# First loads of three stages: prompt pages loaded inside the state-space stage, the first tile's statistics waiting for the tile alone, V signalled apart

## The chip, the cores and the metric

The kernel runs on one core of one Trainium2 chip. The core has five engines that run their own instruction queues and meet only at semaphores: TensorE (PE, matmuls, with PEld for its weight loads), VectorE (DVE), ScalarE (ACT), GpSimd (POOL) and SyncE (SP, which here only issues DMAs). DMAs issued by SP, by ACT and by POOL go to one queue each (q1, q10 and q0) and run on the same 16 DMA engines. Everything is fp32. The metric is device microseconds (us) of the core for one launch.

## The reference, cut to what matters

One decoder layer over 1024 prompt rows and 8 sample rows, each of width 1024. The parts that the change touches:

```python
hp = layer_norm(x_prompt, emb_ln_g, emb_ln_b)            # and hs for the 8 sample rows
z, xbc, dt, q, kc, vc, ks, vs, kw, vw, g = in_proj_split(hp, w_in[l])
y_ssd, h_new, c_new = ssd_mixer(z, xbc, dt, ...)         # state-space heads
# attention, branch 1: K and V rows squeezed block by block (64 rows) with a small MLP
blk = raw.reshape(bn, nc, CMP_BLOCK, NSA_KV_HEADS, HEAD_DIM) + pe[:, None, :]
hid = silu(einsum('bclhd,ldf->bchf', blk, w1) + b1)
kc  = einsum('bchf,fd->bchd', hid, w2) + b2
# branches 2 and 3: selected blocks and a sliding window
p = softmax(where(mask, q @ k.T, NEG)); o = p @ v
```

The MLP of the first branch runs over the prompt's own rows (16 blocks of 64) and over the cached rows of the 8 samples (8192 rows each, fetched through a page table, 128 rows to a page). After attention come the output projection, routing, 64 experts and a last layer norm, none of which the change touches.

## The kernel before

The kernel is a row of stages, each with its own buffers and its own program on every engine. All engines meet at a barrier between two stages, so an engine's first instruction of a stage cannot run before the slowest engine has left the stage before. Inside a stage the order on each engine is the order of the code; nothing reorders it. Only SP's, ACT's and POOL's DMAs run on after they are issued.

**project** (line 75 on; trace 0 to 412 us). Eight tiles of 128 prompt rows and one of 8 sample rows. Per tile DVE computes the layer norm: statistics (L172, L174), a power on POOL (L248, L250), subtract and scale (L178), times gain (L181), plus bias (L183). PE transposes the tile (L267), ACT copies it out of PSUM (L330), and PE multiplies it with the columns of w_in: K/V (pKV), q (pQ), the window's K/V and gates (pW), x/B/C (pX, L292), then transposes rotated heads (L301 to L306), then z (pZ). Before L301 PE waits until DVE has rotated q and k (`roped`, L213). DVE's loop does the layer norm of tile t+1 first and only then evacuates and rotates tile t. SP issues, in this order: the first tile of x (L118), gain and bias (L119, L120), the identity (L121), six small constants (L124 to L129), five pieces of w_in (L132), the next tile of x (L148). One semaphore counts all nine constants; DVE waits for the full count before its first layer norm (L167), PE before its first transpose (L261).

**ssd** (trace 413 to 536 us). The state-space scan in 8 chunks of 128 rows. SP loads constants, the first two chunks of silu(z) into zt0 and zt1 (L452, L453), the compress stage's first-layer weights w1 (4 MB, L458) and the samples' states h0 (8 loads, L460). Then it stores two small rows (L462, L464) and enters a loop: when DVE has used zt of chunk c (`gated`), it loads chunk c+2 into the same buffer (L469); when chunk c's y is ready, it stores it (L471). DVE multiplies chunk c by zt in L587, and for c of 2 or more also waits there until y of chunk c-2 has been stored, because it reuses that buffer.

**compress** (trace 536 to 823 us). PE multiplies w1 (as the stationary operand) with page data, 64 matmuls for K and 64 for V per group (L949, `layer1`), ACT applies silu (L1001), PE applies w2 (L961 to L975). Group by group: first the prompt's 8 pages with one page of position embedding (36 columns), then 16 groups of 32 cached pages (128 columns). Three buffers X hold pages. The prompt's pages go into the third one, X2: SP loads the position page (L919) and the first half of each block's channels (16 DMAs of 32 KB, L914), ACT the second half (16 more). PE waits for all 33. The source rows are read as runs of 32 floats (128 bytes). A cached group is loaded by three engines, 12 pages by SP, 12 by ACT, 8 by POOL (L906), with the addresses read from the page table; the third group can go into X2 only when the prompt's layer 1 has been through it.

**attend** (trace 823 us on). SP loads two diagonal masks, a window mask and four other constants (L1112), then V of both branches (two loads of 512 KB in rows of 512 bytes, L1114). All nine count on one semaphore, for which PE waits before its first matmul (L1153). From that one DVE builds a block-diagonal V (L1235), PE scores the compressed branch (L1198), and the long loop over tiles follows, in which PE reads `v_rows` for the first time (L1192).

Of the kernel before, what the change touches and what calls it, by code (L numbers as in the profile page):

```python
# [25 lines left out]
P = 128  # L26
# [48 lines left out]
def project(nc, k, d):  # L75

    with ExitStack() as ctx:
# [10 lines left out]
        w = sb("w_in_sb", [P, DC, D_IN])  # L88
# [16 lines left out]
        consts, x_loaded, x_taken = sem("consts"), sem("x_loaded"), sem("x_taken")  # L105
        stats_ready, rstd_ready, xn_ready, xn_stored = sem("stats_ready"), sem("rstd_ready"), sem("xn_ready"), sem("xn_stored")
# [10 lines left out]
        def _(sp):  # L117
# [6 lines left out]
            sp.dma_start(rope_c[:], d["rope_c"]).then_inc(consts, 16)  # L124
            sp.dma_start(rope_s[:], d["rope_s"]).then_inc(consts, 16)
            sp.dma_start(k.mask_le[:], d["mask_le"]).then_inc(consts, 16)
            sp.dma_start(k.ones[:], d["ones"]).then_inc(consts, 16)
            sp.dma_start(k.cw[:], d["conv_w"]).then_inc(consts, 16)
            sp.dma_start(k.cb[:], d["conv_b"]).then_inc(consts, 16)  # L129
# [32 lines left out]
        def _(v):  # L162
# [4 lines left out]
            v.wait_ge(consts, 16 * 9)  # L167

            def layer_norm(t, R):
# [12 lines left out]
                v.drain()  # L182
                nc.vector.tensor_tensor(xn[0:R, :], xn[0:R, :], bias[0:R, :], ALU.add).then_inc(xn_ready, 1)  # L183
# [46 lines left out]
            layer_norm(0, P)  # L230
# [27 lines left out]
        def _(pe):  # L258
            pe.sem_inc(hT_in_psum, 1)
            pe.sem_inc(heads_in_psum, 1)  # L260
            pe.wait_ge(consts, 16 * 9)  # L261

            def tile(t, R):
# [8 lines left out]
                def rows(out, c0, n):  # L272
                    for c in range(DC):
                        mm = nc.tensor.matmul(out[0:R, 0:n], hT[:, c, 0:R], w[:, c, c0:c0 + n],
                                              start=(c == 0), stop=(c == DC - 1))
# [14 lines left out]
                for ch in range(DC):  # L290
                    for c in range(DC):
                        mm = nc.tensor.matmul(pX[:, ch // 4, (ch % 4) * P:(ch % 4) * P + R],  # L292
                                              w[:, c, C_X + ch * P:C_X + (ch + 1) * P], hT[:, c, 0:R],
# [75 lines left out]
def alloc_xbc(nc, ctx, k):  # L369
# [4 lines left out]
    k.cw, k.cb = sb("conv_w_sb", [P, DC, 4]), sb("conv_b_sb", [P, DC])  # L374

# [11 lines left out]
def ssd(nc, k, d):  # L387

    with ExitStack() as ctx:
# [56 lines left out]
        def _(sp):  # L446
# [397 lines left out]
def compress(nc, k, d):  # L844
# [4 lines left out]
    with ExitStack() as ctx:  # L849
# [26 lines left out]
        pt_loaded = sem("pt_loaded")  # L876
        block = ctx.enter_context(nc.Block())
        PX = NB - 1
# [4 lines left out]
        prompt = X[PX][:].rearrange("p (g b k h c) -> p g b k h c", b=2, k=2, h=2, c=EC)  # L883
# [25 lines left out]
        def load_prompt(eng, s):  # L909

            rows = d["kv_cmp_prompt"].rearrange("(g b l) (k h s c) -> s l g b k h c", b=2, l=64, k=2, h=2, s=2)
            for g in range(NPP):
                for b in range(2):
                    eng.dma_start(prompt[s * 64:s * 64 + 64, g, b], rows[s, :, g, b]).then_inc(pages_loaded[PX], 16)  # L914
# [30 lines left out]
        def layer1(x, h, moving, n):  # L945
# [5 lines left out]
            mm.then_inc(pages_used[x], 1)  # L951

        @block.tensor
        def _(pe):
            pe.wait_ge(k.w1_loaded, 16)
            pe.wait_ge(pages_loaded[PX], PROMPT_DMAS)
            layer1(PX, 1, lambda c, kv: prompt[:, 0:NPP + 1, :, kv, :, c], 4 * (NPP + 1))
# [23 lines left out]
            def step(b, h, x, n, last):  # L981
                pe.wait_ge(pages_loaded[x], n * direct + direct + (PROMPT_DMAS if x == PX else 0))
                pe.wait_ge(pool_pages_loaded[x], n * pool + pool)
                pe.wait_ge(hid_ready[h], b + 1)
                layer1(x, h, lambda c, kv: cached[x][:, c, kv], 4 * GP)
# [7 lines left out]
        def _(act):  # L993
            act.sem_inc(hid_ready[0], 1)
            for x in range(NB - 1):
# [8 lines left out]
            load_prompt(act, 1)  # L1004
# [3 lines left out]
            act.wait_ge(pages_used[PX], 1)  # L1008
# [15 lines left out]
        def _(v):  # L1024
            v.wait_ge(consts, 64)
            v.wait_ge(pages_used[PX], 1)
# [23 lines left out]
def attend(nc, k, d):  # L1050


    with ExitStack() as ctx:
# [29 lines left out]
        consts = sem("att_consts")  # L1083
# [8 lines left out]
        NC_ = 9  # L1092
# [14 lines left out]
        def _(sp):  # L1107
# [5 lines left out]
            for v_sb, rows in zip(V, (d["kv_sel_prompt"], d["kv_win_all"][0:SEQ])):  # L1113
                sp.dma_start(v_sb[:], rows.rearrange("(t p) c -> p t c", p=P)[:, :, P:KV]).then_inc(consts, 16)  # L1114
# [36 lines left out]
        def _(pe):  # L1151
# [31 lines left out]
            def values(s, gr):  # L1183
                t, c, br = pairs[s]
# [1619 lines left out]
def build(nc, d, phases=99):  # L2804
    with ExitStack() as ctx:
# [3 lines left out]
        with ExitStack() as until_routed:  # L2809
            alloc_room(nc, until_routed, k)  # L2810
            with ExitStack() as kept:
                alloc_kept(nc, kept, k)
                with ExitStack() as early:
# [6 lines left out]
                k.of_compress = k.sems[len(k.of_project) + len(k.of_ssd):]  # L2820
                alloc_window(nc, kept, k)
# [25 lines left out]
```

## Time and profile before

| what | us |
|---|---|
| median of 3 runs (lowest, highest) | 2484.72 (2484.19, 2484.76) |
| the profiled execution, its time | 2485.38 |
| its span, first to last instruction | 2483.7 |
| PE busy in the span | 2240.5 (90%) |
| DVE, ACT, POOL busy | 797.3 (32%), 461.8 (19%), 398.9 (16%) |
| mean granted clock of PE | 0.932 of full |

The span is what the trace shows; the 1.7 us that the profiled execution took beyond it lie outside. PE is the busiest engine by far, so time is to be looked for where PE stands still, and in what released it. The view of waits lists for each engine which of its lines stood still, what ended that, and for how long; the timeline lists instructions in order of time with the idle time ahead of each in brackets; the view of windows gives busy time, granted clock and the DMA engines' share for chosen stretches. "SPq" is SP's queue of DMA-issuing instructions: its duration is how long the issue held SP, not how long the transfer took. The time from issue to landing stands in the view of DMA issues.

### The profile page before, as it was taken

What the parts mean: (1) busy time and instruction counts of PE and PEld (TensorE: products, weight loads), DVE (VectorE), ACT (ScalarE), POOL (GpSimd) and SP (SyncE); (2) the same over time, 40 slices, a digit from 0 to 9 for tenths busy, and PEclk for the clock granted to TensorE, in tenths of its full rate; (3) what the DMA queues carried; (4) which work ended last, traced back from release to release, by engine and by line L of the source; (5) the groups of instructions that cost most, each with busy time, mean ns of one, the idle gap of its engine ahead of it and who ended that gap; (6) DMA issues with size and microseconds to landing.
All of it is one profiled execution on the core that took longest, in us unless ns stands there. A gap on an engine that the chain in (4) does not pass through costs nothing. (4 is left out here: it accounts for less than half of the span.)

```text
span 2483.7 us, 37660 instructions
## 1 busy us (share of the span) xinstructions
PE 2240.5 (90%) x11523; PEld 1643.2 (66%) x11523; DVE 797.3 (32%) x2239; ACT 461.8 (19%) x1053; POOL 398.9 (16%) x631
## 2 busy tenths in 40 slices
PE   7999998949999599999887998969999999999990
PEld 4676755829999566777653543547777777777760
DVE  3434332640000244445423667611111111111115
ACT  1111112410000045544220110001111111111111
POOL 0000000222222043222100010012222222222212
PEclk9999996957999679999897999989999999999995
DMA  6111102257986610000404210069999999999984
GB/s 243 49 34 49 34 25 106 70 136 232 290 289 211 145 46 6 10 6 5 168 40 142 90 53 18 26 237 347 355 351 361 348 360 357 348 358 349 360 258 162
DMA packets 183740, 439.11 MB, mean 177 GB/s; under 512 B 49836, under 2 KB 119412, under 8 KB 157208
## 3 DMA queue, kind: packets, MB, share of 16 engines
q1 hardware_dynamic: 125616, 326.95, 35.5%
q0 software_dynamic: 26016, 85.16, 13.4%
q10 hardware_dynamic: 32000, 25.70, 3.3%
q8 instruction: 50, 0.82, 0.1%
q14 instruction: 58, 0.48, 0.1%
HBM read 383.02 MB, written 69.78 MB: 182 GB/s over the span
## 5 line engine op out<-in xcount | busy, mean ns | idle before, releaser
L949 PE MATMUL ph<-pages,weight_room 128*128 128x128 f32 (+1 forms) x2176 | 260.0, 284 | 21.9 <-DMA pages<-o_kv_cmp_prompt 21.9
L949 PEld LDWEIGHTS ph<-pages,weight_room 128*128 128x128 f32 x2176 | 258.4, 201 | 23.0 <-issue 22.6
L2480 PE MATMUL e_pG<-e_gate,e_xT 128*128 128x256 f32 x1072 | 244.8, 382 | 1.1 <-ACT e_xT L2520 1.1
L2480 PE MATMUL e_pG<-e_up,e_xT 128*128 128x256 f32 x1072 | 242.3, 379 | 0.0
L2494 PE MATMUL e_pY<-e_down,e_hT 128*128 128x512 f32 x536 | 241.2, 593 | 0.5 <-ACT e_hT L2537 0.5
L2480 PEld LDWEIGHTS e_pG<-e_up,e_xT 128*128 128x128 f32 x1072 | 203.7, 190 | 27.7
L2480 PEld LDWEIGHTS e_pG<-e_gate,e_xT 128*128 128x128 f32 x1072 | 200.5, 192 | 26.5 <-ACT e_xT L2520 1.6
L2434 POOL DMA_INDIRECT s_acc<-e_y,add_rows x67 | 106.4, 1587 | 572.4 <-ACT e_y L2554 566.7
L2566 DVE TENSOR_TENSOR e_h<-e_silu,e_pG 128x256 f32<-128x256 f32 x67 | 28.2, 421 | 436.2 <-ACT e_silu L2533 436.2
L2494 PEld LDWEIGHTS e_pY<-e_down,e_hT 128*128 128x128 f32 x536 | 96.8, 190 | 96.9 <-issue 96.8
L1192 PE MATMUL att_pO<-v_rows,probsT 128*128 128x128 f32 x1056 | 143.9, 281 | 0.0
L292 PEld LDWEIGHTS pX<-weight_room,w_in_sb 128*128 128x128 f32 x1152 | 139.8, 204 | 1.3 <-issue 0.5
L292 PE MATMUL pX<-weight_room,w_in_sb 128*128 128x128 f32 (+1 forms) x1152 | 139.9, 282 | 0.0
L1192 PEld LDWEIGHTS att_pO<-v_rows,probsT 128*128 128x128 f32 x1056 | 133.0, 198 | 0.0
L1963 PE MATMUL r_pO<-weight_room,mixT 128*128 128x512 f32 (+1 forms) x288 | 127.9, 603 | 2.4 <-ACTq L2085 2.4
L1139 POOL TENSOR_TENSOR inv_sum<-row_sum,minus_one 128x1 f32<-128x1 f32 x128 | 70.4, 550 | 259.0 <-ACTq L1326 257.4
L1324 ACT ACTIVATE probs<-probs,neg_max 128x640 f32<-128x640 f32 (+7 forms) x128 | 94.2, 736 | 64.7 <-DVEq L1253 64.6
L2533 ACT ACTIVATE e_silu<-e_pG 128x256 f32<-128x256 f32 x67 | 25.7, 384 | 403.2 <-PE e_pG L2480 403.2
L1963 PEld LDWEIGHTS r_pO<-weight_room,mixT 128*128 128x128 f32 (+1 forms) x288 | 51.8, 182 | 72.3 <-issue 69.2
L906 POOL DMA_DIRECT2D pages<-i_cache_kv_cmp x128 | 70.3, 549 | 178.8 <-issue 129.5
L1179 PEld LDWEIGHTS att_pT<-ident,probs 128*128 128x128 f32 x528 | 57.2, 142 | 55.1 <-issue 51.6
L1179 PE MATMUL att_pT<-ident,probs 128*128 128x128 f32 x528 | 87.7, 290 | 1.7 <-ACT probsT L1333 0.7
(499 smaller groups left out, 2777.5 us busy)
## 6 DMA issues: line engine op xcount, KB each, us to landing
e_gate<-i_exp_gate SPq DMA_DIRECT2D x67, 1024.0 KB, 6.8
e_up<-i_exp_up SPq DMA_DIRECT2D x67, 1024.0 KB, 8.8
e_down<-i_exp_down SPq DMA_DIRECT2D x67, 1024.0 KB, 8.2
pages<-i_cache_kv_cmp ACTq DMA_DIRECT2D x192, 128.0 KB, 6.3
pages<-i_cache_kv_cmp SPq DMA_DIRECT2D x192, 128.0 KB, 5.9
pages<-i_cache_kv_cmp POOLq DMA_DIRECT2D x128, 128.0 KB, 5.4
w_in_sb<-i_w_in SPq DMA_DIRECT2D x3, 2048.0 KB, 12.2
weight_room<-i_x SPq DMA_DIRECT2D x8, 512.0 KB
```

The costliest lines, as they stand in the source:

```text
L292: mm = nc.tensor.matmul(pX[:, ch // 4, (ch % 4) * P:(ch % 4) * P + R], w[:, c, C_X + ch * P:C_X + (ch + 1) * P], hT[:, c, 0:R], start=(c = ...
L906: eng.dma_start(X[x][:, at:at + KV], d["cache_kv_cmp"][bass.ds(page * PAGE, PAGE)]).then_inc(loaded[x], 16)
L949: mm = nc.tensor.matmul(ph[h][:, kv * P:kv * P + n], w1[:, kv, c], moving(c, kv), start=(c == 0), stop=(c == EC - 1))
L1139: nc.gpsimd.tensor_tensor(inv[:, at:at + 1], L[:, at:at + 1], minus_one[:], ALU.pow)
L1179: mm = nc.tensor.transpose(pT[:, i // 4, (i % 4) * P:(i % 4 + 1) * P], Sm[s % 2][gr][:, i * P:(i + 1) * P], k.ident[:])
L1192: mm = nc.tensor.matmul(pO[gr][:, 0:P], PT[gr][:, i], V[br][:, k0 + i], start=(i == 0), stop=(i == n - 1))
L1324: nc.scalar.activation(Sm[s % 2][gr][:, 0:n], Sm[s % 2][gr][:, 0:n], ACT.Exp, bias=nm[:, at:at + 1], scale=-1.0, accum_out=L[:, at:at + 1])
L1963: mm = nc.tensor.matmul(pO[0:R, n], mT[:, c, 0:R], k.w_out[:, c, n * 512:(n + 1) * 512], start=(c == 0), stop=(c == DC - 1))
L2434: g.indirect_dma_start(d["acc"], bass.IndirectOffsetOnAxis(add_rows[u][:], 0), ysb[u][:].rearrange("p a b -> p (a b)"), None, compute_op=A ...
L2480: mm = nc.tensor.matmul(pG[u][:, at:at + FE], xT[u][:, c], w[u][:, c], start=(c == 0), stop=(c == DC - 1))
L2494: mm = nc.tensor.matmul(pY[u][:, h], hT[u][:, f], wd[u][:, f, h * 512:(h + 1) * 512], start=(f == 0), stop=(f == 1))
L2566: nc.vector.tensor_tensor(hid[u][:], sg[u][:], pG[u][:, FE:2 * FE], ALU.mult).then_inc(h_ready, 1)
```

## The change

In **project**, SP issues the first two pieces of w_in right behind the identity, and the six small constants after them, on a semaphore of their own. DVE's first statistics wait for x alone; the wait for gain, bias and identity moves to the multiplication by gain, and the wait for the six others behind the first layer norm. The 288 columns for the window's K/V and the gates are loaded into a new buffer `prompt_pages`, which has just that size.

In **ssd**, SP issues the 33 loads of the prompt's pages into `prompt_pages` (free by then) right behind the loads of h0. In **compress** these loads are gone from SP and from ACT; PE waits for the new semaphore. All three buffers X are free for cached pages from the start. In **attend**, the two loads of V count on a semaphore of their own, for which PE waits at its first use of V.

```diff
+        w = sb("w_in_sb", [P, DC, D_IN - WG])
+        w_wg = k.prompt_pages[:].rearrange("p (c n) -> p c n", c=DC)
...
             for n, (a, b) in enumerate(((C_KV, C_WG), (C_Q, C_KV), (C_WG, C_Z), (C_X, D_IN), (C_Z, C_X))):
-                sp.dma_start(w[:, :, a:b], w_dram[:, :, a:b]).then_inc(w_in_loaded[n], 16)
+                sp.dma_start(weights(a, b), w_dram[:, :, a:b]).then_inc(w_in_loaded[n], 16)
+                if n == 1:
+                    sp.dma_start(rope_c[:], d["rope_c"]).then_inc(more_consts, 16)
...
+                    sp.dma_start(k.cb[:], d["conv_b"]).then_inc(more_consts, 16)
...
-            v.wait_ge(consts, 16 * 9)
...
+                if first:
+                    v.wait_ge(consts, 16 * 3)
                 nc.vector.tensor_tensor(xn[0:R, :], xn[0:R, :], gain[0:R, :], ALU.mult)
...
-            layer_norm(0, P)
+            layer_norm(0, P, first=True)
+            v.wait_ge(more_consts, 16 * 6)
...
-            pe.wait_ge(consts, 16 * 9)
+            pe.wait_ge(consts, 16 * 3)
...
+def load_prompt_pages(sp, k, d):
+    at = SEQ // PAGE * KV
+    sp.dma_start(k.prompt_pages[:, at:at + KV], d["pe_page"]).then_inc(k.prompt_loaded, 16)
+    dst = k.prompt_pages[:].rearrange("p (g b k h c) -> p g b k h c", b=2, k=2, h=2, c=EC)
+    rows = d["kv_cmp_prompt"].rearrange("(g b l) (k h s c) -> s l g b k h c", b=2, l=64, k=2, h=2, s=2)
+    for s in range(2):
+        for g in range(SEQ // PAGE):
+            for b in range(2):
+                sp.dma_start(dst[s * 64:s * 64 + 64, g, b], rows[s, :, g, b]).then_inc(k.prompt_loaded, 16)
...
                 sp.dma_start(h0[:, b], d["state_ssm"][b].rearrange("(c q) n -> q c n", q=P)).then_inc(prep, 16)
+            load_prompt_pages(sp, k, d)
             sp.wait_ge(conv_sb, 1)
...
-            sp.dma_start(X[PX][:, NPP * KV:(NPP + 1) * KV], d["pe_page"]).then_inc(pages_loaded[PX], 16)
-            load_prompt(sp, 0)
...
-            pe.wait_ge(pages_loaded[PX], PROMPT_DMAS)
-            layer1(PX, 1, lambda c, kv: prompt[:, 0:NPP + 1, :, kv, :, c], 4 * (NPP + 1))
+            pe.wait_ge(k.prompt_loaded, PROMPT_DMAS)
+            layer1(prompt_used, 1, lambda c, kv: prompt[:, 0:NPP + 1, :, kv, :, c], 4 * (NPP + 1))
...
-            for x in range(NB - 1):
+            for x in range(NB):
                 act.sem_inc(pages_used[x], 1)
...
-            load_prompt(act, 1)
...
-                sp.dma_start(v_sb[:], rows.rearrange("(t p) c -> p t c", p=P)[:, :, P:KV]).then_inc(consts, 16)
+                sp.dma_start(v_sb[:], rows.rearrange("(t p) c -> p t c", p=P)[:, :, P:KV]).then_inc(v_loaded, 16)
...
             def values(s, gr):
+                if s == 0 and gr == 0:
+                    pe.wait_ge(v_loaded, 32)
```

What this moves on SP in ssd, where it stands between the loads of the samples' states (state_ssm_sb) and the first reload of zt, before:

```order
L458 DMA weight_room<-i_cmp_w 128x8192
L460 DMA state_ssm_sb<-i_state_ssm 128x4x128 x8
L462 DMA o_conv_prompt<-cvp 3x1024 [waits conv_sb]
L464 DMA o_conv_sample<-cvo 8x1024 [waits conv_sb]
L469 DMA zt<-s_z_silu 128x512 [waits gated]
L471 DMA s_mix<-y_0 128x512 [waits y_ready]
```

and on the same queue with the change:

```order
L484 DMA weight_room<-i_cmp_w 128x8192
L486 DMA state_ssm_sb<-i_state_ssm 128x4x128 x8
L394 DMA prompt_pages<-i_pe_page 128x256
L400 DMA prompt_pages<-o_kv_cmp_prompt 64x4x32 x32
L489 DMA o_conv_prompt<-cvp 3x1024 [waits conv_sb]
L491 DMA o_conv_sample<-cvo 8x1024 [waits conv_sb]
L496 DMA zt<-s_z_silu 128x512 [waits gated]
L498 DMA s_mix<-y_0 128x512 [waits y_ready]
```

The 33 issues stand ahead of the reload of zt0 and of the store of the first y.

On DVE at the start of project, first layer norm (stats, mv and rstd are its statistics, weight_room holds x, gain and bias), before:

```order
L164 MEMSET xbcT 128x8x3
L172 BN_STATS stats<-weight_room 128x6 [waits x_loaded,consts]
L172 BN_STATS stats<-weight_room 128x6
L174 BN_AGGR mv<-stats 128x2
L178 TENSOR_SCALAR weight_room<-weight_room,mv,rstd 128x1024 [waits hT_in_psum,xn_stored,rstd_ready]
L181 TENSOR_TENSOR weight_room<-weight_room 128x1024
```

and with the change:

```order
L172 MEMSET xbcT 128x8x3
L179 BN_STATS stats<-weight_room 128x6 [waits x_loaded]
L179 BN_STATS stats<-weight_room 128x6
L181 BN_AGGR mv<-stats 128x2
L185 TENSOR_SCALAR weight_room<-weight_room,mv,rstd 128x1024 [waits hT_in_psum,xn_stored,rstd_ready]
L190 TENSOR_TENSOR weight_room<-weight_room 128x1024 [waits consts]
```

The wait for constants moved four instructions down, to the first reader of gain.

## Rows read from the trace of the kernel before

**Rows 1.** Waits of PE: line, what ended it, us in total, times, longest.
```profile
PE ph L949 <- DMA pages<-o_kv_cmp_prompt: 21.9, 1, 21.9
...
PE pT L267 <- DVE weight_room L183: 15.8, 1, 15.8
PE att_pT L1153 <- DMA v_rows<-s_kv_win_all: 12.2, 1, 12.2
```

**Rows 2.** Timeline of project's first tile: start us, us, engine, line, instruction, idle before.
```profile
2.30 0.43 SPq L121 DMA_DIRECT2D ident<-i_ident  x1
...
9.75 1.29 DVE L172 BATCH_NORM_STATS2 stats<-weight_room 128x6 f32<-128x512 f32 x2 [8.38 <-DMA conv_b_sb<-i_conv_b]
...
39.10 14.45 PE L292 MATMUL pX<-weight_room,w_in_sb 128*128 128x128 f32 x128
41.41 1.29 DVE L172 BATCH_NORM_STATS2 stats<-weight_room 128x6 f32<-128x512 f32 x2 [25.66 <-DMA weight_room<-i_x]
...
51.77 0.34 SPq L140 DMA_DIRECT2D o_kv_cmp_prompt<-weight_room  x1
...
53.28 0.47 PEld L301 LDWEIGHTS pT<-ident,weight_room 128*128 128x128 f32 x4
```

**Rows 3.** Windows of project: stretch, busy us by engine, PE clock, DMA share, GB/s.
```profile
0.00:5.00 5.00, 0.00 (x0) 0.00 (x0) 0.33 (x2) 1.30 (x2) 0.35 (x7) 1.00 0.43 155
...
35.00:40.00 5.00, 5.00 (x26) 3.94 (x25) 0.00 (x0) 0.00 (x0) 0.00 (x0) 1.00 1.05 393
```

**Rows 4.** DMA issues: engine, count, KB each, median us from issue to landing.
```profile
zt<-s_z_silu SPq DMA_DIRECT2D x8, 256.0 KB, 2.8
...
ident<-i_ident SPq DMA_DIRECT2D x1, 64.0 KB, 5.8
...
slot_mask<-i_slot_mask SPq DMA_DIRECT2D x1, 4.0 KB, 1.6
```

**Rows 5.** Timeline of SP's queue in ssd.
```profile
419.28 16.82 SPq L460 DMA_DIRECT2D state_ssm_sb<-i_state_ssm  x8
436.53 0.48 SPq L462 DMA_DIRECT2D o_conv_prompt<-cvp  x1
```

**Rows 6.** Timeline of DVE in ssd, third chunk.
```profile
459.31 0.69 DVE L587 TENSOR_TENSOR y<-y,zt 128x512 f32<-128x512 f32 x1 [0.19 <-issue]
461.94 0.69 DVE L623 TENSOR_TENSOR xdt<-ssd_pX,pr 128x512 f32<-128x512 f32 x1 [1.94 <-PE ssd_pX L757]
```

**Rows 7.** Issue times of the h0 loads: ns min/median/max, first and last start.
```profile
L460 SPq DMA_DIRECT2D state_ssm_sb<-i_state_ssm x8: 478/1043/7806, 419.3 to 435.3; - x8
```

**Rows 8.** Timeline of compress: SP, POOL and PE.
```profile
536.18 0.26 SPq L918 DMA_DIRECT2D page_row<-i_page_table  x1
...
536.91 10.52 SPq L914 DMA_DIRECT2D pages<-o_kv_cmp_prompt  x16
539.85 2.46 POOL L906 DMA_DIRECT2D pages<-i_cache_kv_cmp  x4 [6.52 <-issue]
...
552.45 27.49 PE L949 MATMUL ph<-pages,weight_room 128*128 128x36 f32 x128 [21.90 <-DMA pages<-o_kv_cmp_prompt]
...
583.52 44.83 PE L949 MATMUL ph<-pages,weight_room 128*128 128x128 f32 x384
...
806.42 14.56 PE L949 MATMUL ph<-pages,weight_room 128*128 128x128 f32 x128
```

**Rows 9.** Windows of compress.
```profile
552.00:580.00 28.00, 27.49 (x128) 27.38 (x128) 0.00 (x0) 0.00 (x0) 0.00 (x0) 0.50 0.77 242
...
555.00:560.00 5.00, 5.00 (x25) 5.00 (x25) 0.00 (x0) 0.00 (x0) 0.00 (x0) 0.50 1.10 348
```

**Rows 10.** Timeline of attend's start.
```profile
827.80 0.42 SPq L1112 DMA_DIRECT2D slot_mask<-i_slot_mask  x1
...
834.48 0.79 PE L1153 MATMUL att_pT<-vc_p,spread 16*128 16x128 f32 x2 [12.19 <-DMA v_rows<-s_kv_win_all]
...
876.55 0.39 PE L1192 MATMUL att_pO<-v_rows,probsT 128*128 128x128 f32 x2
```

More of the change, by code:

```diff
@@ L86, in sem, with weights @@
             return k.sems[-1]
-        w = sb("w_in_sb", [P, DC, D_IN])
+        w = sb("w_in_sb", [P, DC, D_IN - WG])
+        w_wg = k.prompt_pages[:].rearrange("p (c n) -> p c n", c=DC)
+        def weights(a, b):
+            if (a, b) == (C_WG, C_Z):
+                return w_wg
+            return w[:, :, a:b] if b <= C_WG else w[:, :, a - WG:b - WG]
         room = k.room
@@ L166, in _, with layer_norm @@
             v.sem_inc(rows_stored, 48)
-            v.wait_ge(consts, 16 * 9)
-            def layer_norm(t, R):
+            def layer_norm(t, R, first=False):
                 v.wait_ge(x_loaded, t * 16 + 16)
@@ L273, in rows @@
                     for c in range(DC):
-                        mm = nc.tensor.matmul(out[0:R, 0:n], hT[:, c, 0:R], w[:, c, c0:c0 + n],
+                        mm = nc.tensor.matmul(out[0:R, 0:n], hT[:, c, 0:R], weights(c0, c0 + n)[:, c],
                                               start=(c == 0), stop=(c == DC - 1))
@@ L292, in tile @@
                         mm = nc.tensor.matmul(pX[:, ch // 4, (ch % 4) * P:(ch % 4) * P + R],
-                                              w[:, c, C_X + ch * P:C_X + (ch + 1) * P], hT[:, c, 0:R],
+                                              weights(C_X, D_IN)[:, c, ch * P:(ch + 1) * P], hT[:, c, 0:R],
                                               start=(c == 0), stop=(c == DC - 1))
@@ L374, in alloc_xbc, with alloc_prompt_pages @@
     k.cw, k.cb = sb("conv_w_sb", [P, DC, 4]), sb("conv_b_sb", [P, DC])
+def alloc_prompt_pages(nc, ctx, k):
+    k.prompt_pages = ctx.enter_context(nc.sbuf_tensor("prompt_pages", [P, (SEQ // PAGE + 1) * KV], F32))
+    k.prompt_loaded = ctx.enter_context(nc.semaphore("prompt_loaded"))
+def load_prompt_pages(sp, k, d):
[7 more added lines that the diff above has]
+                sp.dma_start(dst[s * 64:s * 64 + 64, g, b], rows[s, :, g, b]).then_inc(k.prompt_loaded, 16)
 def alloc_room(nc, ctx, k):
@@ L875, in compress @@
         pe_folded, kv_in_psum, kv_copied = sem("pe_folded"), sem("cmp_kv_in_psum"), sem("cmp_kv_copied")
-        pt_loaded = sem("pt_loaded")
+        pt_loaded, prompt_used = sem("pt_loaded"), sem("prompt_used")
         block = ctx.enter_context(nc.Block())
-        PX = NB - 1
         NPP = SEQ // PAGE
         cached = [X[u][:].rearrange("p (g c k b) -> p c k g b", c=EC, k=2, b=4) for u in range(NB)]
-        prompt = X[PX][:].rearrange("p (g b k h c) -> p g b k h c", b=2, k=2, h=2, c=EC)
+        prompt = k.prompt_pages[:].rearrange("p (g b k h c) -> p g b k h c", b=2, k=2, h=2, c=EC)
         def groups(eng, step):
@@ L907, in load_pages @@
                                   d["cache_kv_cmp"][bass.ds(page * PAGE, PAGE)]).then_inc(loaded[x], 16)
[L909 to L914, printed above, removed]
         @block.sync
@@ L943, in _, with layer1 @@
             groups(g, step)
-        def layer1(x, h, moving, n):
+        def layer1(used, h, moving, n):
             for kv in range(2):
@@ L981, in step @@
             def step(b, h, x, n, last):
-                pe.wait_ge(pages_loaded[x], n * direct + direct + (PROMPT_DMAS if x == PX else 0))
+                pe.wait_ge(pages_loaded[x], n * direct + direct)
                 pe.wait_ge(pool_pages_loaded[x], n * pool + pool)
                 pe.wait_ge(hid_ready[h], b + 1)
-                layer1(x, h, lambda c, kv: cached[x][:, c, kv], 4 * GP)
+                layer1(pages_used[x], h, lambda c, kv: cached[x][:, c, kv], 4 * GP)
                 if h == 0 and not (isinstance(b, int) and b == 0):
@@ L2812, in build @@
                 alloc_kept(nc, kept, k)
+                until_compressed = kept.enter_context(ExitStack())
+                alloc_prompt_pages(nc, until_compressed, k)
                 with ExitStack() as early:
```

22 lines of the change are left out of this document (11 added, 11 removed).

## The prediction, made before the changed kernel ran

> **What bounds the kernel now.** PE is busy for 90% of the span and every other engine for less than a third, so I read the view of waits for PE first. Of its longest waits three belong to stages whose first loads this change moves [rows 1]: 21.9 us in compress until the prompt's pages have landed, 15.8 us at the very start until the first tile is normalised, 12.2 us at the start of attend until V has landed. Then I read the timeline around each of them, to see what else would have held PE, and SP's queue in ssd, because that is where 33 DMAs go. A barrier between two stages lets a time saved in one pass on to the next whole, as long as the later stage's own order doesn't change; after attend nothing is changed.
>
> **Compress: the 33 prompt loads.** SP's first instruction of the stage is at 536.18 and PE's first matmul at 552.45 [rows 8]. All engines are released by one barrier, so with the pages already there PE starts within some 0.2 us of SP, at about 536.35: 552.45 - 536.35 = 16.1 us. The rest of the 21.9 us lies ahead of the barrier and stays. Behind it the same chain runs: 128 prompt matmuls of 27.49 us, then silu and the small matmuls up to 583.52 [rows 8], so the first cached group would start at 583.52 - 16.1 = 567.4. What is late next could be its pages. SP and ACT no longer issue 32 prompt loads ahead of them, so they can start like POOL's, near 539.85 [rows 8]. By 567.4 there is time for 27.5 us of loading at 348 GB/s [rows 9], 9.6 MB, and a group is 32 pages of 128 KB, 4.2 MB (12 us, so about 552). If the three queues mixed everything that may start at once (two groups whole and 20 pages of the third, 84 pages, 11.0 MB, 31.6 us), the first group could be complete only at 571.5, and 4.0 us of the gain would go. I take 16.1, with 12.1 as the lower end. The upper end is 16.3 (PE at SP's own time).
>
> A rule of the Trainium skill bears on PE's clock there. PE was busy 27.49 of 28 us with prompt matmuls, and the granted clock was 0.50, the 1.2 GHz level, throughout [rows 9]; the 128 matmuls of a cached group take 14.56 us at full clock [rows 8]. By the page "TensorE: Matmul & The Clock Gate", section "Part 1: The HAM clock gate", sustained matmul activity releases the throttle. The trace doesn't agree for these narrow matmuls of 36 columns, and by the trace the sum keeps 27.49 us; by the page they could run at the other level, which is a rival below.
>
> **ssd: what the moved loads cost.** SP ends its eight h0 issues just before 436.53 [rows 5]. Behind them now come the position page (about 0.4 us) and 32 prompt loads. In compress SP needed 10.52 us for 16 of these [rows 8], 0.658 each; 32 x 0.658 + 0.4 = 21.5 us. Queued behind them on SP are two small stores (0.85 us with their gaps), the reload of zt0 for chunk 2, the store of chunk 0's y, and the later reloads and stores. DVE waits for the first two in its third gate, L587 at 459.31 [rows 6]. With zt's landing of 2.8 us [rows 4] the gate could run at 436.53 + 21.5 + 0.85 + 2.8 = 461.7, 2.4 us late. But DVE then stands idle for 1.94 us until PE has turned the next chunk [rows 6], and PE doesn't wait for the gate. So about 0.4 us is lost once; the next reload is wanted a chunk (9 us) later, and SP has caught up by then. From the other side: the h0 loads have 512 runs each where a prompt load has 256, and their median issue was 1.043 us [rows 7]; half of that, 0.52, makes the gate come at 458.7 and costs nothing. The whole 1.043 (1.09 with its gap), if runs don't count, gives 436.53 + 35.3 + 3.65 = 475.5, 14.2 us lost behind the slack. I take 0.3, from the nearest row, and keep 0 and 14.2.
>
> The Trainium skill's page "DMA: Bandwidth & Descriptors", section "Issuing engines are not separate DMA queues", says that issuing from two engines saves only issue time, which is usually small beside the transfer. Here the row says otherwise, since 0.658 us of issue for 32 KB is the larger part. By the page SP would be free as soon as the bytes are through, and the ssd term would be 0 instead of 0.3.
>
> **Project: the first tile.** DVE's first statistics start at 9.75, when the last small constant has landed [rows 2]. x is first in the queue, and by 5.0 us 155 GB/s x 5 us = 0.78 MB have been moved [rows 3], more than its 0.5 MB, so they could start at 5.1, 4.65 us sooner; the identity is there at 2.30 + 5.8 = 8.1 [rows 2, 4], ahead of its first use. PE's matmuls would move from 15.8 to about 11.2, and pX would end at 39.10 + 14.45 - 4.65 = 48.9 instead of 53.55 [rows 2]. But then PE wants the rotated heads, and these come behind the layer norm of the second tile, whose x lands at 41.41; they were ready at 51.77, when SP began to store them, and PE began at 53.28 [rows 2]. So of 4.65 us only 53.28 - 51.77 = 1.5 us are left, unless the second x lands sooner. It stands behind all of w_in, and the DMA engines are saturated (share 1.05 at 393 GB/s [rows 3]); the same bytes are ahead of it as before. What the earlier issue of the weights can fill is idle time of the first 5 us, where the share was 0.43 [rows 3]: at most 2.85 us, and x, gain and bias are ahead in both kernels. I take 0.4, so 1.9 us in all, between 1.5 and 4.35. That PE starts so much ahead also gives 3 us of cover if a piece of w_in lands later. In the other tiles PE has no gap to give, so the 1.9 us pass to the end of the stage. Reading pW's columns from another buffer changes no shape and costs nothing.
>
> **Attend: V apart.** PE's first matmul then waits for the masks alone; the last of them is issued at 827.80 and lands 1.6 us later [rows 4, 10], at 829.4 instead of 834.48 [rows 10]: 5.0 us. DVE and PE work one after the other from there, so all of it counts. V has landed by 834.48, and its first reader is at 876.55 - 5.0 [rows 10], 37 us of cover. Between 4.0 (another mask is last) and 5.5.
>
> **Sum.** 16.1 - 0.3 + 1.9 + 5.0 = 22.7 us. The profiled execution took 2485.38 us (span 2483.7 and 1.7 outside it) and would take 2462.7. The median of the runs is 0.66 us below that execution, so I predict 2462.0.
>
> **Rivals.**
> *SP is held longer in ssd.* If a prompt load costs what an h0 load costs at the median, 14.2 us go: 2462.0 + 13.9 = 2475.9. For it: one queue now carries what two carried, right behind w1 and h0. Against it: the pace of 0.658 was measured with ACT's queue issuing as many beside it [rows 1, 8].
> *The same place, slower than before.* The eight h0 loads took 16.82 us, 2.1 each on average, because the queue was full [rows 5]. At that pace 32 loads take 67.3 us, the gate comes at 507.9, and behind the slack 46.6 us are lost: 2484.7 - 23.0 + 46.6 = 2508. It is a loss from 1.37 us a load on (436.53 + 0.4 + 32 x 1.37 + 3.65 is 23 us behind 461.25). Against it: h0 waited for 4 MB of w1 ahead of it, and 32 loads bring only 1 MB.
> *The first cached group becomes late.* 4.0 us lost in compress: 2466.0. Against it: each queue issues group by group.
> *The prompt matmuls run at full clock.* 27.49 - 14.56 = 12.9 us more: 2449. Against it: rows 9.
> *It doesn't do what it says.* PE finds another wait at 536 and the 16.1 us stay, 2478. What it waits for besides is w1, issued ahead of h0 at 419.28 [rows 5], 117 us earlier.
>
> **Chances.** The forecast's case 76% (own range 2458 to 2466, the ends of the terms and a granted clock that may change a little sooner or later against the work), late pages 7%, SP held 8%, full clock 5%, no effect in compress 2%, slower 2%. The range from 2456 to 2470 leaves out about 17%. A difference of 0.2%, 5 us, is about what a measurement of this kernel can tell from none. Faster by more 0.95, within 0.03, slower 0.02.
>
> **What would show it.** PE's first prompt matmul within 0.5 us of SP's first DMA of compress, and the wait for the prompt's pages gone; the third gate in ssd at most 3 us later against its neighbours, and its wait named as zt or y stored; PE in tile 0 standing still before the head transposes for 2 to 3 us; PE's first matmul of attend 5 us sooner after the barrier. It would be wrong if ssd grew by more than 3 us, if the first cached group waited for pages, or if the 22.7 us were there after attend and gone at the end.

## The result, and the profile after

| | before | changed |
|---|---|---|
| median, us | 2484.19 | 2469.94 |
| lowest to highest of 5 | 2481.39 to 2484.76 | 2467.19 to 2473.91 |
| the profiled execution, its time and span | 2485.38, 2483.7 | 2467.19, 2465.5 |

The ratio of the changed kernel to the one before is 0.9945, with a 95% interval of 0.9933 to 0.9956: 10.9 to 16.6 us faster. Two later series of the same program gave 0.9927 (0.9915 to 0.9940) and 0.9947 (0.9934 to 0.9961). Forecast were 2462.0 us and a gain of 22.7, so the direction was right and over a third of the gain is missing: the median lies above the forecast's own range (2458 to 2466) and just inside the wide one (to 2470). The profiled execution was the shortest of its five runs: it gained 18.2 us. What the traces show of the spread between runs comes below.

First, where the 18.2 us lie. The table takes the time from SP's first DMA of one stage to SP's first DMA of the next, read from the timelines; its other rows are the experiments below.

| stage length, us | project | ssd | compress | attend | sample | the rest |
|---|---|---|---|---|---|---|
| before | 413.04 | 123.15 | 288.86 | 377.66 | 116.31 | 1164.68 |
| changed | 412.05 | 125.05 | 272.91 | 373.27 | 117.65 | 1164.56 |
| changed, second trace | 412.00 | 125.51 | 272.75 | 373.13 | 117.61 | 1164.12 |
| changed, third trace | 412.00 | 128.77 | 272.66 | 373.12 | 121.12 | 1165.47 |
| project_alone | 411.82 | 123.11 | 289.18 | 378.05 | 119.06 | 1164.33 |
| pages_alone | 412.24 | 128.21 | 272.84 | 377.75 | 116.32 | 1164.25 |
| v_alone | 412.40 | 123.05 | 288.86 | 372.57 | 117.69 | 1164.91 |
| second_x_earlier | 409.09 | 127.39 | 273.04 | 373.30 | 117.74 | 1164.07 |
| tile0_filled | 415.43 | 125.25 | 272.98 | 373.17 | 117.77 | 1164.54 |
| pages_spread | 410.42 | 122.44 | 273.73 | 374.80 | 117.04 | 1163.87 |
| both_moves | 409.13 | 123.15 | 273.62 | 374.72 | 116.97 | 1164.92 |
| store_earlier_too | 407.17 | 122.43 | 273.61 | 374.81 | 117.06 | 1165.22 |

A trace has a spread of its own: against the one trace of before, v_alone, which leaves project as it was, has that stage 0.64 us shorter, and project_alone, which leaves the later stages as they were, has sample 2.75 us longer.

Compress gave 15.95 us and attend 4.39, nearly what was forecast. Project gave 0.99 instead of 1.9, ssd took 1.90 instead of 0.3, and the sample stage, in which nothing was changed, took 1.34.

**Compress and attend.** The timeline of the changed kernel; the number in brackets is idle time ahead of the instruction. Its rows answer to [rows 8, 10]:

```profile
537.10 0.26 SPq L937 DMA_DIRECT2D page_row<-i_page_table  x1
537.28 27.49 PE L966 MATMUL ph<-prompt_pages,weight_room 128*128 128x36 f32 x128 [6.01 <-PEq L415]
...
568.35 1.86 PE L966 MATMUL ph<-pages,weight_room 128*128 128x128 f32 x7
...
812.77 0.42 SPq L1128 DMA_DIRECT2D slot_mask<-i_slot_mask  x1
814.61 0.79 PE L1169 MATMUL att_pT<-vc_p,spread 16*128 16x128 f32 x2 [7.35 <-DMA slot_mask<-i_slot_mask]
```

PE starts 0.18 us behind SP where it had started 16.27 behind; the rest of its idle time lies ahead of the barrier. The cached group at 568.35 has no wait in front of it, so its pages were there. In attend the last mask decides now, and PE starts 1.84 us behind its issue.

**Project, first tile.** The same view, answering to [rows 2]:

```profile
4.62 1.28 DVE L179 BATCH_NORM_STATS2 stats<-weight_room 128x6 f32<-128x512 f32 x2 [3.25 <-DMA weight_room<-i_x]
11.16 1.97 PE L277 MATMUL pT<-ident,weight_room 128*128 128x128 f32 x8 [11.16 <-DVE weight_room L192]
34.46 14.45 PE L302 MATMUL pX<-weight_room,w_in_sb 128*128 128x128 f32 x128
42.02 1.29 DVE L179 BATCH_NORM_STATS2 stats<-weight_room 128x6 f32<-128x512 f32 x2 [30.91 <-DMA weight_room<-i_x]
52.31 0.63 PE L311 MATMUL pT<-ident,weight_room 128*128 128x128 f32 x4 [3.40 <-DVEq L222]
53.47 8.69 PE L284 MATMUL pZ<-w_in_sb,weight_room 128*128 128x512 f32 x16
62.95 0.33 SPq L152 DMA_DIRECT2D s_z_silu<-weight_room  x1
```

In the trace of before the last two were

```profile
54.48 7.03 PE L274 MATMUL pZ<-w_in_sb,weight_room 128*128 128x512 f32 x16
62.31 0.33 SPq L144 DMA_DIRECT2D s_z_silu<-weight_room  x1
```

The first matmuls came 4.65 us sooner. The second x landed at 42.02, though, 0.6 us later than before, so PE stood still for 3.40 us ahead of the heads, and pZ behind that took 8.69 us, where it had taken 7.03. The windows of the changed kernel around it (stretch, busy time by engine, PE's granted clock, DMA share, GB/s) show at which clock:

```profile
51.00:53.40 2.40, 1.09 (x10) 1.12 (x11) 1.80 (x11) 0.00 (x0) 0.00 (x0) 1.00 0.07 23
53.40:56.80 3.40, 3.40 (x6) 1.41 (x5) 3.23 (x13) 2.70 (x5) 0.00 (x0) 0.50 0.31 102
56.80:60.00 3.20, 3.20 (x9) 1.48 (x8) 2.87 (x12) 0.00 (x0) 0.00 (x0) 1.00 0.00 0
```

Behind the idle time the clock was granted at 0.50, the 1.2 GHz level, in a stretch in which PE was busy throughout. Tile 0's last store, at 62.95, is thus 0.64 us later than in the trace of before.

**ssd.** The timelines of SP, DVE and PE around the third gate, answering to [rows 5, 6]:

```profile
435.96 21.45 SPq L400 DMA_DIRECT2D prompt_pages<-o_kv_cmp_prompt  x32
...
458.74 0.43 SPq L498 DMA_DIRECT2D s_mix<-y  x1
...
461.85 0.69 DVE L614 TENSOR_TENSOR y<-y,zt 128x512 f32<-128x512 f32 x1 [4.07 <-DMA s_mix<-y]
464.04 1.13 PE L813 MATMUL ssd_pS<-xdd,Bt 128*128 128x256 f32 x4 [1.94 <-DVEq L652]
```

The trace of before has that store some ten us sooner:

```profile
448.87 0.35 SPq L471 DMA_DIRECT2D s_mix<-y  x1
```

The 32 loads held SP for 21.45 us, 0.67 each, while the DMA engines were busy for a share of 0.42 only (window 436.0 to 457.4). The wait that follows is named: DVE could not use y's buffer before the store of chunk 0's y, which stood behind the loads, had landed. Against the start of the stage the gate came 3.5 us later than before (49.80 us for 46.27). 2.2 us behind it PE's next matmul ran, after 1.94 us of standing still, though the prediction had said that PE would not wait. The page "DMA: Bandwidth & Descriptors" of the Trainium skill, section "Issuing engines are not separate DMA queues", holds issue time for usually small beside the transfer; these 21.45 us for 1 MB are not, and they cost time.

### The profile page after: what moved, and what is told of

It is laid out like the page before. It is cut to its first block and busy times, and to the rows that moved or that the text cites. A ratio compares the mean times of both kernels' runs of the same rounds, so it can differ in the third digit from the quotient of the medians.

```text
span 2465.5 us, 37659 instructions
## 1 busy us (share of the span) xinstructions
PE 2242.3 (91%) x11523; PEld 1645.9 (67%) x11523; DVE 796.9 (32%) x2239; ACT 461.2 (19%) x1053; POOL 397.5 (16%) x631
## 5 line engine op out<-in xcount | busy, mean ns | idle before, releaser
L966 PE MATMUL ph<-pages,weight_room 128*128 128x128 f32 x2048 | 232.7, 277 | 0.0
L966 PEld LDWEIGHTS ph<-pages,weight_room 128*128 128x128 f32 x2048 | 231.1, 194 | 0.7 <-issue 0.2
```

The costliest lines, as they stand in the source:

```text
L966: mm = nc.tensor.matmul(ph[h][:, kv * P:kv * P + n], w1[:, kv, c], moving(c, kv), start=(c == 0), stop=(c == EC - 1))
```

## The experiments

**One part at a time.** Three kernels apply one part of the diff to the kernel before: project_alone the order of loads and the waits of the first tile; pages_alone the prompt's pages (with pW's columns in their buffer); v_alone this:

```diff
-        NC_ = 9
+        NC_ = 7
...
-                sp.dma_start(v_sb[:], ...).then_inc(consts, 16)
+                sp.dma_start(v_sb[:], ...).then_inc(v_loaded, 16)
...
             def values(s, gr):
+                if s == 0 and gr == 0:
+                    pe.wait_ge(v_loaded, 32)
```

> The kernel before with the first part alone: order of the loads and the waits of the first tile in project. Theory A (the second x ends tile 0, and it lands no sooner): PE turns the first tile 4.6 us sooner than in before, stands idle for 3 to 4 us ahead of the head transposes, the granted clock falls once behind that idle time, and the z_silu store of tile 0 comes within 1 us of before's 62.31 us; what is left at the start of the state-space stage is 0 to 1.5 us, and the time is 2483 to 2485 against 2484.2 for the kernel before. Rival B (the term as predicted): the tile's stores come 1.9 us sooner and the time is 2482.3. Rival C (a part that looks harmless costs elsewhere): the stores come sooner but the time is above 2486.

Measured: 2487.38 against 2485.21, ratio 1.0007 (0.9998 to 1.0015). The part alone brings nothing that can be measured. Theory A holds in the stage:

```profile
41.76 1.29 DVE L172 BATCH_NORM_STATS2 stats<-weight_room 128x6 f32<-128x512 f32 x2 [30.95 <-DMA weight_room<-i_x]
52.07 0.63 PE L304 MATMUL pT<-ident,weight_room 128*128 128x128 f32 x4 [3.28 <-issue]
53.19 8.73 PE L277 MATMUL pZ<-w_in_sb,weight_room 128*128 128x512 f32 x16
62.72 0.33 SPq L145 DMA_DIRECT2D s_z_silu<-weight_room  x1
```

1.22 us were won by the end of project, as A allows, though 0.64 of them are no more than v_alone shows with project untouched. The sample stage lost 2.75 (table), so the time lies above A's, where C had it, though C's condition, stores that come sooner, isn't met.

> The kernel before with the second part alone: the prompt's pages loaded within the state-space stage (with the columns of pW in their buffer until then). Theory A (the trace of the changed kernel, stage by stage): PE's first prompt matmul 0.2 us behind SP's first DMA of compress (16.1 us sooner), the state-space stage 1.5 to 2.2 us longer because DVE's third gate waits some 4 us for the store of the first chunk's y, which stands behind the 33 loads on SP; 16.1 - 1.9 = 14.2 us gained, 2470.0 against 2484.2. Rival B (the state-space stage grew by contention of the transfers with w1 and h0, not by the queue): the stage is longer, but DVE's third gate is not what waits. Rival C (part of the gain is given back later by the granted clock): gained at the start of compress, under 12 us at the end.

Measured: 2473.29, ratio 0.9949 (0.9936 to 0.9962). Compress gained 16.02, as A says, but ssd lost 5.06, more than the 1.5 to 2.2 that A allowed. DVE's third gate waited 5.10 us for the same store (rival B falls), PE then stood still for longer than in the changed kernel, and its clock fell, as the timeline and one window show:

```profile
436.38 22.64 SPq L397 DMA_DIRECT2D prompt_pages<-o_kv_cmp_prompt  x32
463.60 0.89 DVE L611 TENSOR_TENSOR y<-y,zt 128x512 f32<-128x512 f32 x1 [5.10 <-DMA s_mix<-y]
465.98 1.92 PE L810 MATMUL ssd_pS<-xdd,Bt 128*128 128x256 f32 x4 [3.17 <-DVEq L649]
```

```profile
466.00:470.00 4.00, 4.00 (x17) 3.65 (x18) 3.54 (x6) 0.00 (x0) 0.58 (x1) 0.57 0.10 39
```

> The kernel before with the third part alone: V's loads in attend on a semaphore of their own. Theory A: PE's first matmul of attend 4.8 to 5.0 us sooner behind the barrier, later matmuls of the stage equally far ahead, the time 2479.3 against 2484.2. Rival B (PE starts earlier into work at the lower granted clock, so that the stretch at 0.50 only begins sooner and is longer): at the end of the stage under 4 us are left, 2480.5 or more. Rival C: the wait for V comes back at the first values and nothing is gained, 2484.

Measured: 2481.29, ratio 0.9984 (0.9976 to 0.9993), 1.7 to 6.0 us faster. Attend gained 5.09 and the sample stage gave 1.38 back. A holds for the stage; the time is one that B allowed, but B's loss within attend is not there.

**The same program again.**

> The changed kernel once more, word for word, for the spread of its runs (2467.2 to 2473.9 with mean granted clocks of 0.932 to 0.936). Theory A (the runs differ by the granted clock alone): the median lies between 2467 and 2474 again, the runs with the higher mean clock are the shorter ones, about 2 us for each 0.001, and the traced run differs from the first trace only in where and how long the clock stands at 0.50. Rival B (they differ by when transfers land): runs of one mean clock lie 4 us or more apart, and the traced run has waits of PE for DMAs that the first trace does not have.

Measured: 2468.20 (2465.10 to 2469.44), ratio 0.9927. Its traced run is like the first trace to within 0.5 us in every stage, and PE has no wait for a DMA in it that the first trace lacks, so nothing speaks for B here. A doesn't hold as it was put either: a run at a mean clock of 0.936 took 2469.44 us and one at 0.935 took 2466.82. The third series' trace shows one source of the spread.

> The changed kernel once more, beside the kernel above on the same chip and for its spread: a median between 2467 and 2471, and the same marks as in its first two traces up to the router (within 0.5 us), since nothing in it has changed. A trace whose marks differ by over 1 us ahead of the experts' stage would speak for transfers, or another granted clock, as the source of the spread.

Measured: 2471.15 (2469.56 to 2474.83), ratio 0.9947. The traced run was the longest, 2474.83, and its marks do differ ahead of the experts: ssd took 128.77 us and the sample stage 121.12. Timeline of ssd, then two windows of this run, then the one window of the first trace that answers to them:

```profile
462.36 0.69 DVE L614 TENSOR_TENSOR y<-y,zt 128x512 f32<-128x512 f32 x1 [4.27 <-DMA s_mix<-y]
464.54 1.13 PE L813 MATMUL ssd_pS<-xdd,Bt 128*128 128x256 f32 x4 [2.14 <-DVEq L652]
```

```profile
466.00:470.00 4.00, 4.00 (x22) 4.00 (x21) 2.30 (x5) 0.00 (x0) 0.00 (x0) 0.51 0.14 55
470.00:473.00 3.00, 3.00 (x10) 1.97 (x10) 1.38 (x2) 0.00 (x0) 0.00 (x0) 0.51 0.05 18
```

```profile
466.00:470.00 4.00, 4.00 (x30) 3.28 (x29) 3.30 (x6) 0.29 (x2) 0.00 (x0) 1.00 0.17 66
```

One program, one wait (4.27 and 4.07 us), nearly the same idle time of PE (2.14 and 1.94): in one run the clock stood at 0.51 behind it, in the other at 1.00, and ssd differed by 3.72 us. So the hold on SP has two prices: 1.9 to 2.4 us where the clock stayed up (the first two traces and tile0_filled) or 4.2 to 5.6 where it fell (this one, pages_alone, second_x_earlier).

**The second x sooner.**

```diff
             for n, (a, b) in enumerate(...):
+                if n == 3:
+                    sp.wait_ge(x_taken, 1)
+                    sp.dma_start(xin[:], d["x"][P:2 * P]).then_inc(x_loaded, 16)
...
+            store_x(0, P)
+            store_rows(0, P, d["kv_cmp_prompt"][0:P], d["kv_sel_prompt"][0:P])
-            with sp.Fori(0, NT - 1) as t:
+            with sp.Fori(1, NT - 1) as t:
```

These lines stand behind the issue of the piece with that n: n = 3 is x's columns, n = 4 z's.

> The changed kernel with the second tile's x issued between the last two pieces of w_in (ahead of z's columns) instead of behind them; all else as changed. Theory A (the second x is what ends tile 0): it lands at about 36 us instead of 42.0, the heads are rotated before PE has finished pX at 48.9, PE's 3.4 us of idle time are gone, the granted clock stays at its upper level behind it, and the z_silu store of tile 0 comes 5.0 us sooner (57.9 instead of 62.9); 5 us less in all, about 2463.5 against some 2468.5 for the changed kernel. Rival B (z's columns now end the tile): PE waits 1 us or more for them ahead of pZ. Rival C (the transfers ahead only share the bandwidth, and pX's columns land later): PE waits before pX, and under 2 us are gained.

Measured: 2470.43, ratio 0.9946 (0.9932 to 0.9959): no gain at the end. In the tile x landed at 35.41, and then another wait was there, the store of the first tile's normalised rows, queued behind w_in:

```profile
43.37 0.81 DVE L190 TENSOR_SCALAR weight_room<-weight_room,mv,rstd 128x1024 f32<-128x1024 f32 x1 [6.39 <-DMA s_xres<-weight_room]
```

PE's idle time shrank to 2.33 us, the clock stayed at 1.00, and project gained 2.96 us of the 5.0, against the trace of the changed kernel. ssd then took 127.39: the hold on SP at its higher price took 2.34 of them (the clock was 0.58 from 462 to 466, behind 3.16 us in which PE stood still). So A's wait is gone, its gain is not, and neither B nor C is what came.

**Work in the idle time.** PE gets matmuls behind pX of the first tile alone (`fill=8` there, 0 in the others):

```diff
                 mm.then_inc(xbc_done, 1)
+                for c in range(fill):
+                    nc.tensor.matmul(pZ[0:R, 0:512], hT[:, c, 0:R], weights(C_KV, C_KV + 512)[:, c],
+                                     start=(c == 0), stop=(c == fill - 1))
```

> The changed kernel with eight more matmuls of 128x512 (into pZ's bank, whose values are overwritten) on PE behind pX of the first tile, so that PE has work in the 3.4 us in which it waits for the rotated heads; nothing is loaded sooner. Theory A (the granted clock fell because PE had stood still): the clock stays at its upper level, pZ of tile 0 takes 7.0 us instead of 8.7, the z_silu store of tile 0 comes 1.6 us sooner (61.3 instead of 62.9), and with the second x still at 42 us that is all: about 1.6 us less than the changed kernel, 2467. Rival B (the clock falls there for another reason): pZ takes 8.7 us again, and the time is that of the changed kernel or up to 1 us above it.

```profile
48.91 7.03 PE L307 MATMUL pZ<-w_in_sb,weight_room 128*128 128x512 f32 x16
55.78 0.60 PE L314 MATMUL pT<-ident,weight_room 128*128 128x128 f32 x4
...
56.87 7.03 PE L284 MATMUL pZ<-w_in_sb,weight_room 128*128 128x512 f32 x16
```

Measured: 2471.04, ratio 0.9953 (0.9939 to 0.9966). The filler was mis-sized: eight fp32 matmuls are 16 rows of the trace and 7.03 us, twice the idle time of 3.40, so project grew by 3.38. But pZ took 7.03 us instead of 8.69 with the clock at 1.00: with work in the idle time the clock didn't fall. That agrees with A and doesn't prove it, since in the trace of the next experiment it didn't fall either, with the idle time left as it was.

**The pages spread over the chunks.** The helper takes a part of two pages (eight loads), the position page with part 0:

```diff
-            load_prompt_pages(sp, k, d)
...
                 sp.dma_start(d["mix"][c * P:(c + 1) * P, 0:NG], y2[c % 2][:]).then_inc(y_stored[c % 2], 16)
+                if c < 4:
+                    load_prompt_pages(sp, k, d, c)
```

> The changed kernel with the prompt's pages issued eight at a time behind the stores of the first four chunks' y in the state-space stage (the position page with the first eight) instead of all 33 ahead of them; same transfers, same queue. Theory A (the 33 loads held SP, so the store of the first chunk's y came late and DVE's third gate waited 4 us for it): the wait is gone, the third gate comes 9.2 us behind the second as in the kernel before, the stage is 2 to 2.8 us shorter than in the changed kernel, and the time is 2466 against 2468.5. Rival B (the transfers themselves, beside w1 and h0, slow the stage): it stays 1 us or more longer than before's 123.1 us. Rival C (each eight loads, 5.3 us of SP, now hold the next reload or store): gates of the later chunks wait, and nothing is gained.

```profile
445.56 0.35 SPq L498 DMA_DIRECT2D s_mix<-y  x1
...
446.42 6.54 SPq L401 DMA_DIRECT2D prompt_pages<-o_kv_cmp_prompt  x8
453.01 0.60 SPq L496 DMA_DIRECT2D zt<-s_z_silu  x1
454.79 0.33 SPq L498 DMA_DIRECT2D s_mix<-y  x1
...
456.01 0.69 DVE L616 TENSOR_TENSOR y<-y,zt 128x512 f32<-128x512 f32 x1 [0.19 <-issue]
```

Measured: 2466.28 (2464.00 to 2467.78), ratio 0.9929 (0.9916 to 0.9943). The same 33 transfers, in another place of the queue, cost nothing: the store of chunk 0's y, at 445.56, is ahead of them, the gate waits no longer, and ssd takes 122.44 us, 0.7 less than before the change. Theory A holds in the stage; B and C fall. (The loads now run later and no longer right behind w1 and h0; that it was the queue and not those transfers rests on the named wait and on the share of 0.42 above.)

The total is not all due to that. Compress took 0.8 us and attend 1.5 us more than in the changed kernel, the latter at a granted clock of 0.66 over its second 45 us, where the changed kernel had 0.70. And 1.63 us were gained in project, where the two programs are the same. The lines of its first tile, which answer to 52.31, 53.47 and the window from 53.40 above:

```profile
52.41 0.63 PE L311 MATMUL pT<-ident,weight_room 128*128 128x128 f32 x4 [3.05 <-issue]
53.53 7.03 PE L284 MATMUL pZ<-w_in_sb,weight_room 128*128 128x512 f32 x16
```

```profile
53.40:56.80 3.40, 3.40 (x11) 1.66 (x10) 3.23 (x13) 2.70 (x5) 0.00 (x0) 1.00 0.35 113
```

The second x had landed no sooner (42.11) and PE stood still for 3.05 us, but this time the clock stayed at 1.00, and the last store of the tile came at 61.36 instead of 62.95. The first tile, too, has two prices.

**Both, and the store as well.** both_moves joins the two diffs; store_earlier_too adds to it, behind the load of the second x:

```diff
+                    sp.wait_ge(xn_ready, 1)
+                    sp.dma_start(d["xres"][0:P], xn[0:P, :]).then_inc(xn_stored, 16)
...
-            store_x(0, P)
```

> The changed kernel with both moves: the second x ahead of z's columns, and the prompt's pages eight at a time behind the first four stores of y. Theory A (the two losses stand by themselves): 5.0 + 2.4 us less than the changed kernel, 2461, which is about 24 us under the kernel before and near the sum that was predicted. Rival B (later stages give some of it back, as the sample stage gave back 1.3 us in the changed kernel by where its stretch at the lower granted clock falls): the stages up to attend show the 7.4 us, the end 5 or less, 2463.5 or more.

> The kernel with both moves, and the store of the first tile's normalised x (s_xres) also issued ahead of z's columns of w_in: with the second x at 35.4 us DVE then still waited 6.4 us, until 43.4, for that store to leave its buffer. Theory A (that store is the next wait): it has landed by about 38 us, DVE's subtraction comes at 38 instead of 43.4, the heads are rotated before pX ends at 48.9, PE no longer stands idle there (2.3 us), and the z_silu store of tile 0 comes at 57.7 instead of 59.9; 2.2 us less in the stage, 2462 against 2464.2. Rival B (z's columns, now behind 1 MB more, land after 50 us): PE waits ahead of pZ and the store comes later than 58.5. Rival C (the gain in the stage is lost later by where the lower granted clock falls): 57.7, but 2464 or more at the end.

both_moves: 2464.21, ratio 0.9920 (0.9907 to 0.9934). store_earlier_too: 2461.92 (2460.13 to 2462.32), ratio 0.9909 (0.9893 to 0.9924). Of both_moves' 7.4 us the trace shows 4.8 at the start of compress, since tile 0 still waited for the store, and attend takes 1.5 us more as in pages_spread. The time is B's, though the 7.4 us were not there ahead of attend, as B had it. In the last one's tile 0 PE no longer stands still for DVE:

```profile
38.04 0.81 DVE L191 TENSOR_SCALAR weight_room<-weight_room,mv,rstd 128x1024 f32<-128x1024 f32 x1 [1.00 <-POOL rstd L266]
49.22 0.60 PE L317 MATMUL pT<-ident,weight_room 128*128 128x128 f32 x4
50.31 7.03 PE L290 MATMUL pZ<-w_in_sb,weight_room 128*128 128x512 f32 x16
58.00 0.33 SPq L157 DMA_DIRECT2D s_z_silu<-weight_room  x1
```

The store comes near where A put it (58.00 for 57.7), and so does the time. It is the best version: 18.9 to 26.6 us under the kernel before, and its four runs lie within 2.2 us of each other, those of the changed kernel within 4.3 to 6.7 in each series.

## Why the prediction was right in part

Two of the four terms held in mechanism and size. What failed was ssd's term, which was mis-sized, project's, which had the wait for the second x and its cover wrong, and the clock behind waits of PE, which no term had.

- *Compress, 16.1 us: right.* 15.95 in the profiled execution, and the first cached group did not wait. The prompt matmuls took 27.49 us again, at a granted clock of 0.50, so the rival at full clock did not come about.
- *Attend, 5.0 us: right in size.* 4.84 at PE's first matmul behind SP, 4.39 over the stage.
- *ssd, 0.3 us lost: the term that was mis-sized.* The pace of a load was right (0.67 for 0.658). Wrong was the step from SP's last load to the gate. It was reckoned from zt's landing, but the store of y stands one DMA behind zt's reload and landed last, 3.1 us after its issue, so the gate came 3.5 us late in the stage where 2.4 were put. The slack behind it was about right: 3.5 less the 1.94 us that DVE had to spare is 1.6, and 1.9 were lost. "PE doesn't wait for the gate" is true only within that slack: PE's next matmul needs xdd, which DVE makes behind the gate. 1.9 us is the lower price, 4.2 to 5.6 the one where the clock falls behind PE's wait, and the prediction had no clock in this term; the third trace, with 5.6 us, is past the 3 us that it named as a sign of being wrong. (Its low end's gate at 458.7 is a slip: 436.53 + 0.4 + 32 x 0.52 + 3.65 is 457.2. Both lie ahead of 459.31, so that end stays 0.)
- *Project, 1.9 us: wrong in its second step.* That the second x limits the tile was said, and PE's 3 us of standing still too. But x was to land 0.4 us sooner and landed 0.2 to 0.7 later in the traces that have the new order of loads and x still behind all of w_in (41.61 to 42.11, for 41.41); why is open. And the standing still was counted as free cover: it cost 1.66 us through the clock in the changed kernel, and nothing in pages_spread. After eight tiles the stage was still 0.65 us late (358.09 us at the eighth tile's z store, 357.44 before). What made 0.99 us of gain of that is the small last tile, in which the granted clock was 0.67 over the last 36 us of the stage, where it had been 0.62. That is not the term's mechanism, and the forecast can claim no credit for it. Nor is its cause shown: the tile took 1.6 us less in every trace with the new first tile except tile0_filled, and in none without it.
- *"After attend nothing is changed": true of the code, wrong for the time.* The sample stage gave back 1.3 us, and 4.8 in the third trace. In its first 20 us PE's granted clock was 0.66 before and 0.58 after, as windows that begin with the stage show:

```profile
1202.70:1222.70 20.00, 18.04 (x113) 12.07 (x114) 9.29 (x34) 2.45 (x6) 0.53 (x1) 0.66 0.52 184
```

```profile
1183.30:1203.30 20.00, 18.25 (x90) 12.40 (x90) 7.99 (x28) 1.94 (x5) 0.52 (x1) 0.58 0.54 181
```

In both traces PE stood still for 2.84 us ahead of the stage's first matmul. Behind that come the same small matmuls, and the transposes that follow them began 1.92 us into the stage before and 3.56 after. In the third trace the clock was 0.79 over the next 40 us as well, where the first had 0.91. Over all traces the stage took 116.3 to 121.1 us, with nothing in it changed. The Trainium skill's page "TensorE: Matmul & The Clock Gate", section "Part 1: The HAM clock gate", says that the point of the change varies from run to run, because the gate's monitor does not start over with the kernel. The first and the third trace of one program are in keeping with that; no run here tests it.

What decides between the two levels behind an idle time of a few us stays open: it was observed, not steered. The length alone does not. The clock fell behind 2.14 us (ssd, third trace), 3.17 (pages_alone) and 3.40 (tile 0); it stayed up behind 1.94 (ssd, first trace), 2.33 (second_x_earlier, tile 0) and 3.05 (pages_spread, tile 0); behind the sample stage's 2.84 it did either.

So the 22.7 us came to 18.2 in the first traced run: 1.6 us short in ssd, 0.9 in project, 0.6 in attend, 0.2 in compress, and 1.3 given back in the sample stage. In the third trace of the same program the second price of the hold on SP, 3.7 us, and 3.5 more in the sample stage come on top. That is the likely reason why the median of the first series shows 14 us and not 18, but it isn't shown: the slower runs of that series were not traced, and the median run, 2469.94, has the same mean granted clock, 0.936, as the traced one. With the places mended the median is 2461.92, where 2462.0 had been forecast. That agreement is luck, since it comes by other terms: project gains 5.87 us, ssd 0.72, compress 15.25 and attend 2.85, while the sample stage gives back 0.75.

## What to carry to other kernels

A load that is moved to an idle queue is paid for by what stands behind it in program order, stores that free a buffer included: follow each of them to its next reader and on to PE, or place the loads in small groups behind the store that is wanted first. Idle time of PE that a change creates is not free cover: here the clock fell behind some waits of 2 to 3.5 us and not behind others, at 1.7 to 3.7 us a time, and differently from run to run of one program. Before a wait is removed, list the next two waits behind it; in tile 0 three stood in a row (constants, the second x, the store of the first tile's rows), and only with the third gone did the time come.

## What the runs showed that was not expected

Issuing one DMA can hold SP for long: the issue of the second x, right behind the 11.7 MB of w_in, held it for 8.98 us in both kernels (at 21.61 and at 20.93), and for 1.63 us where it stood ahead of z's columns (second_x_earlier). One program's ssd stage took 125.05 or 128.77 us with nearly the same waits (0.2 us apart), the rest of it by the granted clock. And the same 33 loads at other places of one queue changed the stage by 2.6 to 6.3 us (122.44 against 125.05 to 128.77) without a byte more or less.
